# A fused two-block kernel: three quarters of the second feed-forward product as seven half-size products, with ScalarE rounding their high halves

## What was changed

The 4096 hidden features are cut into four quarters. For three of them, the second-layer product (512 x 1024 by 1024 x 1024) is cut into 2 x 2 blocks, and seven products of 256 x 512 by 512 x 512 stand for the eight (Winograd's form of Strassen's scheme); each is 24 matmuls of 512 columns, so 168 for a quarter where 192 stood. The sums of hidden features and of weight blocks are made by VectorE, as are the sums of the products, straight into the residual. The products are put one by one between the eight first-layer units of the next quarter. ScalarE rounds the high halves of the products' operands and of these units, squares the hidden features, and GpSimd keeps the subtractions. The norm's scale is now multiplied into the hidden features, so it is spread to a row by one more matrix product with ones in the first slab. The last quarter's second layer keeps the old form. First-layer and second-layer order and buffers follow from that.

```diff
@@ -1017,21 +1050,26 @@
-            for j in range(1, UPS):
-                weight_unit(pe, U_FF, j, ht_hi, ht_lo, SLAB_FF, False, FLIP3)
-            with pe.Fori(1, FF1_SLABS) as i:
-                weight_slab(pe, i * UPS + U_FF, ht_hi, ht_lo, i + SLAB_FF, False)
-
-            for f in range(FF_HALVES):
-                if f:
-                    with pe.Fori(0, FF1_SLABS) as i:
-                        weight_slab(pe, i * UPS + (f * U_HALF + U_FF), ht_hi, ht_lo, i + (f * SLABS_HALF + SLAB_FF), False)
-                with pe.Fori(0, FF_HALVES - f) as n:
-                    weight_slab(pe, n * FF2_UNITS + (f * U_HALF + U_FF + UPS * FF1_SLABS), ff_hi, ff_lo,
-                                n + (f * SLABS_HALF + SLAB_FF + FF1_SLABS), True, units=FF2_UNITS,
-                                operand=(on["fflo_s"], f * 16 + 1))
-
-            slab, unit, paired = SLAB_END - 1, N_UNITS - FF2_UNITS, FF2_UNITS - 2
+            weight_unit(pe, U_FF, 1, ht_hi, ht_lo, SLAB_FF, False, FLIP3)
+            weight_unit(pe, U_FF, 2, ht_hi, ht_lo, SLAB_FF, False, FLIP3)
+            pe.wait_ge(flip_lo, FLIP3 + KD)
+            pe.wait_ge(diag_ready, 3)
+            nc.tensor.matmul(aux[0][:], const("ones"), diag[:], start=True, stop=True).then_inc(row_summed, 1)
+            weight_unit(pe, U_FF, 3, ht_hi, ht_lo, SLAB_FF, False, FLIP3)
+            weight_slab(pe, U_FF + UPS, ht_hi, ht_lo, SLAB_FF + 1, False)
+
+            pe.wait_ge(row_ready, 3)
+            for q in range(QUARTERS - 1):
+                for i in range(PRODUCTS + 1):
+                    slab, j = SLAB_FF + 2 * (q + 1) + i // UPS, i % UPS
+                    for b in range(4):
+                        weight_piece(pe, U_FF + 2 * UPS * (q + 1) + i, j, b, 2 * j, ht_hi, ht_lo, slab,
+                                     j == 0, j == UPS - 1, False)
+                    if i < PRODUCTS:
+                        product_on_tensor(pe, q, i)
+
+            weight_slab(pe, U_LAST, ff_hi, ff_lo, SLAB_LAST, True, operand=(on["fflo_s"], 1))
+            slab, unit, paired = SLAB_END - 1, U_LAST + UPS, UPS - 2
...
+        EARLY_T, LATE_T = slice(0, T // 2), slice(T // 2, T)
+        LOW_K, HIGH_K = slice(0, TILES), slice(TILES, KD)
+        B11, B12, B22, B21 = range(4)
+        BLOCK_AT = {B11: (0, 0), B12: (0, 1), B22: (1, 1), B21: (1, 0)}
+        BLOCK_OF = (B11, B21, B12, B11, B22, B11, B21)
+        SUM_OF = (0, 0, 2, 1, 0, 3, 4)
+
+        def left_operand(q, i):
+
+            raw_ff = ff[q % 2]
+            return (raw_ff[:, LOW_K, EARLY_T], raw_ff[:, HIGH_K, EARLY_T], raw_ff[:, LOW_K, LATE_T], s1[:], s4[:], s2[:],
+                    raw_ff[:, HIGH_K, LATE_T])[i]
+
+        def product_on_tensor(pe, q, i):
+
+            n = PRODUCTS * q + i
+            pe.wait_ge(a_split, A_SPLIT + n + 1)
+            if n >= 2:
+                pe.wait_ge(prod_out, PROD_OUT + n - 1)
+            for k in range(TILES):
+                pe.wait_ge(p_split, P_SPLIT + TILES * n + k + 1)
+                for tt in range(2):
+                    cols = slice(tt * P, (tt + 1) * P)
+                    done = split_product(pe, aux[2 * (n % 2) + tt][:],
+                                         (a_hi[:, n % 2, k, cols], a_lo[:, n % 2, k, cols]),
+                                         (p_hi[:, k], p_lo[:, k]), k == 0, k == TILES - 1)
+                done.then_inc(prod_used, 1)
+
+        def product_high_on_scalar(act, q, i):
+
+            n = PRODUCTS * q + i
+            if SUM_OF[i]:
+                act.wait_ge(w_sum, W_SUM + 4 * q + SUM_OF[i])
+            else:
+                act.wait_ge(block_in[BLOCK_OF[i]], BLOCK_IN + 16 * (q + 1))
+            for k in range(TILES):
+                if n:
+                    act.wait_ge(prod_used, PROD_USED + TILES * (n - 1) + k + 1)
+                nc.scalar.activation(p_hi[:, k], blk[BLOCK_OF[i]][:, k], ACT.Copy).then_inc(p_high, 1)
+
+        def unit_high_on_scalar(act, unit):
+
+            act.wait_ge(raw_in[unit % RING], unit // RING * 16 + 16)
+            act.wait_ge(unit_used, unit - (PARTS - 1))
+            alone(act)
+            nc.scalar.activation(w_hi[:, unit % PARTS], raw[:, unit % RING], ACT.Copy).then_inc(hi_split, 1)
+
+        def operand_high_on_scalar(act, n):
+
+            q, i = divmod(n, PRODUCTS)
+            if n >= 2:
+                act.wait_ge(prod_used, PROD_USED + TILES * (n - 1))
+            act.wait_ge(on["ff_squared"], KD * q + (KD if i else TILES))
+            if 2 <= i <= 5:
+                act.wait_ge(a_sum, A_SUM + 4 * q + (2, 1, 4, 3)[i - 2])
+            nc.scalar.activation(a_hi[:, n % 2], left_operand(q, i), ACT.Copy).then_inc(a_high, 1)
+
+        def squares_on_scalar(act, quarter, s):
+
+            for b in range(4):
+                act.wait_ge(acc_out[b], SLAB_FF + 2 * quarter + s + 1)
+                tile = ff[quarter % 2][:, 4 * s + b]
+                nc.scalar.activation(tile, tile, ACT.Square).then_inc(on["ff_squared"], 1)
+
+        def last_high_on_scalar(act, s):
+
+            act.wait_ge(on["ff_squared"], KD * (QUARTERS - 1) + TILES * (s + 1))
+            for k in range(TILES * s, TILES * (s + 1)):
+                nc.scalar.activation(ff_hi[:, k], ff[(QUARTERS - 1) % 2][:, k], ACT.Copy).then_inc(on["ffhi_s"], 1)
...
@@ -1207,15 +1315,29 @@
                 act.wait_ge(acc_out[t], SLAB_FF)
                 nc.scalar.activation(xn[:, t], X[:, t], ACT.Square,
                                      accum_out=ss[:, t:t + 1]).then_inc(on["x3_squares"], 1)
-            with act.Fori(0, FF_HALVES) as f:
-                with act.Fori(0, FF1_SLABS) as i:
-                    for b in range(4):
-                        act.wait_ge(on["fflo_s"], f * 16 + i * 4 + 1)
-                        wait_bank(act, b, f * SLABS_HALF + i + SLAB_FF, f * U_HALF + i * UPS + (U_FF + UPS - 1))
-                        nc.scalar.activation(ff_r[:, b], acc[b][:], ACT.Relu).then_inc(acc_out[b], 1)
-                    for b in range(4):
-                        act.wait_ge(on["square_s"], f * 16 + i * 4 + (b + 1))
-                        nc.scalar.activation(ff_hi[:, i * 4 + b], ff_s[:, b], ACT.Copy).then_inc(on["ffhi_s"], 1)
+            squares_on_scalar(act, 0, 0)
+            operand_high_on_scalar(act, 0)
+            product_high_on_scalar(act, 0, 0)
+            act.wait_ge(w_split, U_FF + 2 * UPS)
+            unit_high_on_scalar(act, U_FF + 2 * UPS)
+            squares_on_scalar(act, 0, 1)
+            operand_high_on_scalar(act, 1)
+            for q in range(QUARTERS - 1):
+                for i in range(PRODUCTS):
+                    n = PRODUCTS * q + i
+                    if n:
+                        product_high_on_scalar(act, q, i)
+                    unit_high_on_scalar(act, U_FF + 2 * UPS * (q + 1) + i + 1)
+                    if n and n + 1 < PRODUCTS * (QUARTERS - 1):
+                        operand_high_on_scalar(act, n + 1)
+                    if i == 4:
+                        squares_on_scalar(act, q + 1, 0)
+                if q == QUARTERS - 2:
+                    act.wait_ge(p_split, P_SPLIT + TILES * PRODUCTS * (QUARTERS - 1))
+                    last_high_on_scalar(act, 0)
+                squares_on_scalar(act, q + 1, 1)
+                unit_high_on_scalar(act, U_FF + 2 * UPS * (q + 2))
+            last_high_on_scalar(act, 1)
...
+            rstd_diagonal(step)
+            rstd_row(eng, 2)
+            first_half, second_half = slice(0, NC), slice(NC, D)
+
+            def relu_out(quarter, s):
+                slab, unit = SLAB_FF + 2 * quarter + s, U_FF + UPS * (2 * quarter + s)
+                for b in range(4):
+                    wait_bank(eng, b, slab, unit + UPS - 1)
+                    V.scalar_tensor_tensor(out=ff[quarter % 2][:, 4 * s + b], in0=acc[b][:], scalar=0.0, in1=R[:],
+                                           op0=ALU.max, op1=ALU.mult).then_inc(acc_out[b], 1)
+
+            def operand_low(n):
+                q, i = divmod(n, PRODUCTS)
+                eng.wait_ge(a_high, A_HIGH + n + 1)
+                V.tensor_tensor(a_lo[:, n % 2], left_operand(q, i), a_hi[:, n % 2].bitcast(F32),
+                                ALU.subtract).then_inc(a_split, 1)
+
+            def product_out(n):
+                q, i = divmod(n, PRODUCTS)
+                eng.wait_ge(prod_used, PROD_USED + TILES * (n + 1))
+                if n:
+                    eng.wait_ge(prod_out, PROD_OUT + n)
+                for tt in range(2):
+                    bank, early, late = aux[2 * (n % 2) + tt][:], X[:, tt], X[:, 2 + tt]
+                    homes = ((common[:, tt], early[:, first_half]), (early[:, first_half],),
+                             (late[:, second_half], late[:, first_half]), (late[:, second_half], early[:, second_half]),
+                             (early[:, second_half],), (common[:, tt],), (late[:, first_half],))[i]
+                    for at, home in enumerate(homes):
+                        if n == 0 and at == 0:
```

(211 more changed lines are left out.)

## What the kernel has to compute

```python
def second_block(...):                       # h: (1, 512, 1024)
    ...
    h = h + merged @ w_out[l]
    hn = rmsnorm(h, norm2_g[l])
    h = h + jnp.square(jax.nn.relu(hn @ w_ff1[l])) @ w_ff2[l]   # 1024 -> 4096 -> 1024
    return rmsnorm(h, final_g)
```

## Where the time went without the edit

| | |
|---|---|
| median of 3 runs (lowest, highest) | 1214.16 us (1211.78, 1214.39) |
| profiled execution, span | 1212.6 us |
| PE busy | 1168.3 us (96%), 6792 matmuls |
| DVE (VectorE) busy | 649.7 us (54%) |
| ACT (ScalarE) busy | 315.6 us (26%) |
| POOL (GpSimd) busy | 680.5 us (56%) |
| chain that ended last | PE 83%, DVE 7%, POOL 3%, ACT 3% |

### Profiler output for the unedited kernel

The page is one execution under the profiler, slowest core; times in us unless marked ns, Lnnn a source line. Parts: engine busy times, 40 slices in busy tenths (PEclk is TensorE's granted clock), DMA queues, the critical chain, the costliest instruction groups (busy, mean ns, idle before and its releaser), DMA issues.

```text
span 1212.6 us, 18634 instructions
## 1 busy us (share of the span) xinstructions
PE 1168.3 (96%) x6792; PEld 946.3 (78%) x6792; DVE 649.7 (54%) x1196; ACT 315.6 (26%) x666; POOL 680.5 (56%) x610
## 2 busy tenths in 40 slices
PE   8999999998999999999899999999999999999996
PEld 6777787777887887877777777778888888888885
DVE  3887555887824575543877768572544200335022
ACT  3125022124732233212135455310312000113001
POOL 4885244444546686665634433376666666666662
PEclk9999999999999999999999999999999999999998
DMA  7221111114013222224521111123232323333321
GB/s 240 95 90 53 54 53 53 36 54 139 2 42 105 70 87 87 72 81 137 203 73 53 36 53 53 52 83 92 87 104 86 104 89 102 93 97 119 90 87 69
DMA packets 29683, 102.39 MB, mean 84 GB/s; under 512 B 3632, under 2 KB 6064, under 8 KB 28848
## 3 DMA queue, kind: packets, MB, share of 16 engines
q1 hardware_dynamic: 27232, 93.47, 24.6%
q10 hardware_dynamic: 2384, 7.99, 2.1%
HBM read 95.16 MB, written 2.10 MB: 80 GB/s over the span
## 4 chain that ended last, share of the span: by engine, by line
PE 83%; DVE 7%; POOL 3%; ACT 3%; issue 3%; DMA 1%; DVEq 0%; SPq 0%; POOLq 0%; ACTq 0%
PE acc L280 23%; PE acc L282 21%; PE acc L281 21%; POOL w_lo L1688 3%; PE aux L1762 3%; PE aux L789 2%; PE aux L779 2%; PE aux L1743 1%; PE aux L347 1%; PE acc L501 1%; PE aux L919 1%; PE aux L770 1%; PE aux L769 1%; DMA residual<-x 1%; PE aux L699 0%
## 5 line engine op out<-in xcount | busy, mean ns | idle before, releaser
L1680 POOL CAST w_hi<-w_raw 128x1024 fp32r<-128x1024 f32 x164 | 177.0, 1080 | 485.0 <-issue 349.5
L1688 POOL TENSOR_TENSOR w_lo<-w_raw,w_hi 128x256 fp32r<-128x256 f32 x352 | 295.9, 870 | 7.1
L280 PE MATMUL acc<-ht_hi,w_hi 128*128 128x512 f32 x672 | 272.2, 405 | 5.5 <-POOL w_lo L1688 2.2
L282 PE MATMUL acc<-ht_hi,w_lo 128*128 128x512 f32 x672 | 264.7, 394 | 0.0
L281 PE MATMUL acc<-ht_lo,w_hi 128*128 128x512 f32 x672 | 264.2, 393 | 0.0
L1683 POOL TENSOR_TENSOR w_lo<-w_raw,w_hi 128x1024 fp32r<-128x1024 f32 x76 | 188.0, 2473 | 6.1
L280 PEld LDWEIGHTS acc<-ht_hi,w_hi 128*128 128x128 f32 x672 | 127.4, 190 | 35.9 <-POOL w_lo L1688 6.1
L282 PEld LDWEIGHTS acc<-ht_hi,w_lo 128*128 128x128 f32 x672 | 127.3, 189 | 27.6
L281 PEld LDWEIGHTS acc<-ht_lo,w_hi 128*128 128x128 f32 x672 | 127.8, 190 | 24.2 <-issue 0.7
L280 PE MATMUL acc<-w_hi,ht_hi 128*128 128x512 f32 x256 | 105.4, 412 | 0.1
L280 PE MATMUL acc<-w_hi,ff_hi 128*128 128x512 f32 x256 | 100.4, 392 | 2.3 <-POOL w_lo L1683 2.3
(11 more groups left out here) (433 smaller groups left out, 1880.9 us busy)
## 6 DMA issues: line engine op xcount, KB each, us to landing
w_raw<-units SPq DMA_DIRECT2D x164, 512.0 KB, 3.5
cmp_w<-w_kv ACTq DMA_DIRECT2D x4, 1024.0 KB, 7.8
residual<-x SPq DMA_DIRECT2D x4, 512.0 KB, 7.0
k_turned<-k_split SPq DMA_DIRECT2D x8, 256.0 KB, 3.7
result<-normalized SPq DMA_DIRECT2D x4, 512.0 KB, 2.6
consts_sb<-consts SPq DMA_DIRECT2D x1, 1120.5 KB, 7.3
k_turned<-k_split ACTq DMA_DIRECT2D x2, 512.0 KB, 5.5
norm_post_sb<-norm_post ACTq DMA_DIRECT2D x1, 512.0 KB, 4.5
```

The costliest lines, as they stand in the source:

```text
L280: nc.tensor.matmul(bank, ah, bh, start=start, stop=False)
L282: return nc.tensor.matmul(bank, al, bh, start=False, stop=stop)
L1680: nc.gpsimd.tensor_copy(w_hi[:, slot], raw[:, j]).then_inc(hi_split, 1)
L1688: done = nc.gpsimd.tensor_tensor(w_lo[:, slot, kk, cols], raw[:, j, kk, cols], w_hi[:, slot, kk, cols].bitcast(F32), ALU.subtract)
```

## Timing with the edit

The kernel now needs 0.81% more time.

The changed kernel takes 1222.86 us (median of 5 runs, 1218.53 to 1227.10) where the kernel before takes 1212.48 us (5 runs, 1211.78 to 1214.39). The ratio is 1.0081, with a 95% interval of 1.0062 to 1.0099: slower by 10.4 us.

A forecast was written before the change was run, and what follows sets the result against it. The prediction took TensorE's matmuls to bound the feed-forward part and summed 1214.2 - 16.3 + 2 + 17 + 5.4 + 1 = 1223 us, range 1211 to 1233, with chance 0.73 for slower.

The forecast's parts named there:

- 72 matmuls fewer, 16.3 us: Feed-forward part on TensorE: 3 x 24 matmuls taken out, 0.227 us each, all on the path, saving 16.3 us.
- Three waits at the boundaries, 17 us together: At three quarter ends TensorE waits for VectorE, ScalarE and GpSimd to ready the next unit: some 5.3 us each, 17 together.
- the extra microsecond of the third: At the third quarter's end the wait was to be about 1 us longer, since VectorE makes four low halves first.
- Half clock behind each wait, 5.4 us: Behind each of the three TensorE stalls a lowered clock was to lose about 1.8 us, 5.4 us in all.
- The prediction's price of 1.8 us for a stop: After 2.5 us without matmuls, granted clock 0.51 for 3.4 us, nine matmuls instead of fifteen: about 1.8 us lost.
- 2 us for the product with ones: Allowance of 2 us for one added product with ones and a short wait for the norm's scale.
- 1 us for the rest within a quarter: Within a quarter other engines' work should hide; 1 us allowed for VectorE, close to full around the second and fourth product.
- The way to the other side that was named: ScalarE and GpSimd ready the next unit during the last unit's 5.4 us: 1200 us; chance of faster 0.15.

## Looking back

### Why the prediction was right

The main cause: at the end of each of the three quarters ScalarE's order puts the rounding of the next weight unit behind the squares of the hidden features that TensorE has only just finished, so TensorE stands still for a chain through VectorE, ScalarE and GpSimd, 4.98 us each time, and runs at half clock behind it. With the rounding put ahead of the squares, and nothing else changed, the kernel took 1209.75 us instead of 1222.86, and was faster than the kernel before (1212.53) instead of slower.

The prediction was 1223 us; 1222.86 was measured. It counted from 1214.2 us, the median of three runs of the kernel before; five runs gave 1212.48. So 8.8 us more were forecast and 10.4 us came, and that the two times meet to 0.2 us is luck. Point by point:

- **72 matmuls fewer, 16.3 us.** Right. They are 0.227 us apart in the changed kernel too, products included. With the three boundary waits and the wait for the norm's scale removed, the kernel took 1201.19 us, 11.3 us under the kernel before. By the distances of the matmuls' starts TensorE then still lost 5.3 us around short waits for GpSimd (3.4 us shown as idle) and about 1 us to the product with ones; it did not lose the 1.7 us at half clock near the end that the kernel before has in its profile.
- **Three waits at the boundaries, 17 us together.** Right in its cause, link by link: in the changed kernel's timeline the bank is taken out from 983.36, squared from 984.09, the unit is rounded from 984.62 and subtracted from 985.74 us, and TensorE starts at 988.15. The size was 3 x 4.98 = 14.9 us. The step that failed is the extra microsecond of the third: VectorE's four low halves ended at 1158.0 us, ahead of the unit's last matmul at 1159.3, so the third wait was as long as the others (4.87 us shown, 4.83 for the other two).
- **Half clock behind each wait, 5.4 us.** Nearly right: 27 matmuls ran in the 11.0 us behind the three waits; with 20 idle-filling matmuls at each boundary 48 ran there, at a granted clock of 1.00. The difference is 4.8 us in the profiles. The prediction's price of 1.8 us for a stop was read behind the wait near the end of the kernel before; its own count there, nine matmuls where fifteen would have fitted, makes 6 x 0.227 = 1.4 us, and the distances of the starts there make 1.7 us. The filling took only 2.1 us off the median, within the spread of the changed kernel's runs, so the price in a typical run stays open between the two. The Trainium skill, page "TensorE: Matmul & The Clock Gate", section "What's actually happening", lists two states of this clock, 1.2 and 2.4 GHz; the trace agrees, with distances of 0.43 and 0.227 us.
- **2 us for the product with ones.** Too small by a factor of three, and this is the term that was mis-sized. TensorE waited 3.86 us for the diagonal; from the last matmul ahead to the first behind it took 5.30 us instead of 0.227, and three slow matmuls lost 1.4 us more: 6.5 us. The wait is longer than the work it waits for: the four small VectorE instructions that make the diagonal take 0.286 us each elsewhere in the trace, 1.1 us in all, and took 4.23 us here, the longest of them 2.39 us. The last of them ended at about 871.7 us, when GpSimd's subtraction of a weight unit (869.31 to 871.65) ended. Three of VectorE's small instructions ahead of it were drawn out beside GpSimd too, together with it by some 5.8 us; an estimate from these durations is that without this the diagonal would have stood at about 866 us, before TensorE came to it at 867.9. That GpSimd is the cause is read from the trace; no run kept it idle there. With the rounding already put ahead of the squares, the product with ones put later was worth 8.6 us more (1201.19 against 1209.75 us). The two profiles are 9.2 us apart: some 5 us are this wait, about 1.7 us a half-clock stretch near the end that only the slower one has, and 2.3 us lie ahead of the change, where the program is the same.
- **1 us for the rest within a quarter.** The changed kernel has no such wait at all: after a 4.98 us stop the other engines are ahead. They show only when the boundary waits are gone: four waits for GpSimd, 3.4 us.

So terms of +2, +17, +5.4 and +1 came out as +6.5, +14.9, +4.8 and 0: 26.2 instead of 25.4 us. With the 16.3 us that is 9.9 us, beside 10.2 us between the two traces. The errors cancelled, which is luck too. The way to the other side that was named, the next unit being made ready in time and 1200 us, did not happen in this kernel, because the instruction order forbids it; made to happen, together with the later product with ones, it gave 1201.19 us.

Not settled: with the product with ones moved alone, the kernel took 1221.08 us, 1.8 us less, though its profile shows the wait gone. In that profile the changed stretch is 3.3 us shorter; some 5 us came back, but the lower clock lasted longer behind the three boundaries and took 1.7 us of it, and the part ahead of the change took 1.9 us more by itself. Why the lower clock lasted longer stays open, and 1.8 us is within the spread of the changed kernel (1218.53 to 1227.10 us).

### What to carry to other kernels

Fewer matmuls count only if the operands of the next one are ready, so for every engine that prepares operands, ask of each instruction in its queue what it waits for: one that needs the newest result must not stand ahead of one that needs only data long present. Price a stop of TensorE at its length plus what runs at half clock behind it, here 5.0 and about 1.6 us. When a small step moves onto the critical path, size it with the engine that runs beside it, not by its shortest duration.

### What the runs showed of the hardware

A VectorE instruction of 128 x 128 elements, 0.286 us alone, took 2.39 us while GpSimd subtracted in SBUF, and ended within 0.1 us of it. One of 128 x 4 elements, 0.16 us elsewhere in the same chain, took 2.25 us and ended with GpSimd's subtraction before that:

```profile
863.87 2.40 POOL L1935 TENSOR_TENSOR w_lo<-w_raw,w_hi 128x1024 fp32r<-128x1024 f32 x1
864.03 2.25 DVE L433 SCALAR_TENSOR_TENSOR small<-small 128x4 f32<-128x4 f32 x1
869.31 2.34 POOL L1935 TENSOR_TENSOR w_lo<-w_raw,w_hi 128x1024 fp32r<-128x1024 f32 x1
869.35 2.39 DVE L446 TENSOR_SCALAR rstd_diagonal<-consts_sb,small 128x128 f32<-128x128 f32 x1
```

The Trainium skill, page "SBUF — State Buffer", section "Who interferes with whom", says that VectorE in a mode that takes both ports, which `tensor_scalar` can enter, contends with GpSimd for one shared pair of ports, and that the one that comes second is blocked for the whole of the other's instruction; the trace agrees for the 128 x 128 `tensor_scalar`, which started 0.04 us behind GpSimd's, though no run shows in which mode it ran. GpSimd is slowed too: its subtraction of a whole unit took 2.35 us with VectorE idle and up to 3.41 us beside VectorE's sums, and of a half-unit tile 1.28 us and up to 2.30 us.

A short wait costs TensorE more than the idle time shown: with 0.55 us idle, the starts around it lost 0.82 us (995.20 to 996.47 us for two steps of 0.227). The idle time is counted from the end of the matmul ahead, 0.39 us after its start, where the next would have started after 0.227; and the one behind the wait was followed after 0.34 us.

A wait of the same length does not always lower the clock. TensorE waits 2.31 us near the end in the kernel before, and the granted clock of the 3.40 us behind it was 0.51. With the rounding put ahead and the product with ones put later it waits 2.31 us at the same place, and the granted clock behind it, the third number from the end of this line, was 1.00:

```profile
1182.12:1185.50 3.38, 3.38 (x15) 2.81 (x16) 0.69 (x1) 0.81 (x3) 0.00 (x0) 1.00 0.00 0
```

No run shows what decides between the two.
